# Hybrid decoder layer on eight cores: first products of each row block from rounded parts alone, halves of the weights rounded apart, scale and shift on ScalarE, root from the sum in PSUM

## The chip, the cores and the metric

The kernel runs on the 8 cores of one Trainium2 chip. Every core computes the first feed-forward block whole (all 512 tokens) and, after that, its own part of the layer; no core waits for another. The metric is the device time of the slowest core in microseconds (us). Before the change the median of 3 runs is 593.03 us (592.28 to 593.12).

## The reference

```python
h = modulate(rms_norm(x, norm_ffn1), sh1, sc1)          # h * (1 + scale) + shift
x = x + 0.5 * gt1 * ((silu(h @ w_gate) * (h @ w_up)) @ w_down)
h = modulate(rms_norm(x, norm_mix), sh2, sc2)
x = x + gt2 * hybrid_mixer(h, ...)
h = modulate(rms_norm(x, norm_ffn2), sh3, sc3)
x = x + 0.5 * gt3 * swiglu(h, ...)
y = rms_norm(x, norm_final)
# mod = silu(c) @ ada_w + ada_b gives the nine rows sh1, sc1, gt1, ...
# x is 512 x 1024, the feed-forward width is 2816, all in float32
```

Only the opening is touched by the change: the first norm, its shift and scale, and the first four of 22 weight blocks of gate and up.

## The kernel before, in words

**Three products for one.** A float32 product is made of three products of rounded operands: each operand is split in a rounded part ("hi") and a rest ("lo"), and TensorE adds hi*hi, hi*lo and lo*hi in one PSUM bank (`mm3`, lines 1144 to 1146). ScalarE rounds (it copies to the rounded type), VectorE subtracts to get the rest.

**The opening.** x lies transposed, as 8 row blocks k of 128 channels by 512 tokens. The sum of squares over channels comes from TensorE into bank 7 (line 1187, semaphore `ss_done`). VectorE makes the variance of it (`variance`, line 704), ScalarE the reciprocal root (`root_of`, line 504), VectorE one step of Newton on it (`rstd_m2`, lines 710 to 712), and TensorE spreads the factor over the partitions (line 1162, bank 6).

**One row block k** then needs, in this order:

- VectorE: two sums over 1024 elements, the scale and the shift of the 128 channels (`pro_sum(k, 1)`, `pro_sum(k, 0)`, line 744). Their rows come by DMA into three buffers `ada_pro`.
- GpSimd: it adds the bias to the scale, multiplies by the gain, and adds the bias to the shift (lines 428 to 432).
- VectorE: x times scale times factor (`norm_block`, line 732), which writes `tmpA`.
- ScalarE: that plus the shift, rounded: the hi part of h (`norm_hi`, line 495).
- ScalarE: the hi part of the 128 x 1024 lead weights of this row block (`lead_part`, line 522). VectorE: their rest (`lead_part`, line 763).
- VectorE: the rest of h (`norm_lo`, line 739).
- TensorE: 24 matmuls of 128x512 (4 weight blocks `LEAD`, gate or up half f, 3 products) into all 8 banks.

VectorE goes through its steps in one fixed order for every k: the two sums, `norm_block`, `lead_part`, `norm_lo`. ScalarE's order before is: `norm_hi` of block k, then the rounding of the lead weights of block k + 1. Row block 0 is treated apart on TensorE: its eight hi*hi products come first (line 1209), and the sixteen others after them (lines 1214, 1215).

**What sets the order.** Every engine's program is written out by hand; waits are on semaphores. All loads are issued by the SyncE queue in one order: x, the first scale and shift rows, and then lead weights and rows of scale and shift in turn; a row load into a buffer that was used waits for its sum. After these the loads of the weight blocks 4 and up follow; each waits for a buffer that TensorE must have finished with (`slot_used`).

**After the opening** TensorE takes the weight blocks 4 to 21 (48 matmuls each), then the down projection, then the mixer and the second feed-forward. Weight block 4 needs its own split: `hi(LEAD)` on ScalarE (line 488) and `lo(LEAD)` on VectorE (line 699), each behind the last row block's work on its engine.

## Time and profile before

| | us |
|---|---|
| median of 3 runs | 593.03 (592.28 to 593.12) |
| the profiled execution | 593.66 |
| its span, slowest core (core 1) | 591.9 |
| spans of the 8 cores | 589.2 to 591.9 |
| TensorE busy in the span | 573.4 (97%) |
| VectorE / ScalarE / GpSimd busy | 312.2 / 167.9 / 72.6 |

The span runs from the first to the last instruction of a core; the time of the execution is 1.76 us longer. Times in rows are counted from the span's start. A matmul's busy time is longer than its distance to the next one, as matmuls are pipelined: the distance is what adds up. An engine's idle time stands in brackets, with what ended it.

### The profile page before, as it was taken

To read this page: it belongs to the slowest core of one execution; us is meant where nothing else is said; L and a number is where in the kernel's file an instruction comes from. 1 tells how busy PE (TensorE), PEld (TensorE's weight loads), DVE (VectorE), ACT (ScalarE), POOL (GpSimd) and SP (SyncE) were. 2 spreads that over 40 slices of the span, in tenths; PEclk is the share of its full clock that TensorE was granted. 3 is DMA by queue.
4 is the path that set the end of the run, shared out by engine and by line. 5 is a ranking of instruction groups with operands and counts; after the bars stand their busy time and mean duration, and the time that the engine had idled before them with its cause. 6 is when DMAs were issued, how large, how long until landed. Compare 5 with 4: busy or idle time off the path is not lost.

```text
span 591.9 us, 7374 instructions; the slowest of 8 cores (589.2 to 591.9 us)
## 1 busy us (share of the span) xinstructions
PE 573.4 (97%) x3090; PEld 447.7 (76%) x3090; DVE 312.2 (53%) x466; ACT 167.9 (28%) x206; POOL 72.6 (12%) x115
## 2 busy tenths in 40 slices
PE   5899999999999999999999999999999999999994
PEld 3688888888888888888888889996678868643453
DVE  3899766556565366475454236454335778340111
ACT  5434432232322142143122214224034342120011
POOL 0123011111111011111100000005960000000000
PEclk9999999999999999999999999999999999999998
DMA  7999367757757657666652229478999779999992
GB/s 215 325 326 335 99 208 228 228 192 230 241 180 233 208 193 231 216 209 235 224 185 104 92 87 307 156 252 274 321 325 320 255 239 322 341 340 345 345 324 106
DMA packets 26914, 141.97 MB, mean 240 GB/s; under 512 B 3153, under 2 KB 3537, under 8 KB 16770
## 3 DMA queue, kind: packets, MB, share of 16 engines
q1 hardware_dynamic: 18818, 112.14, 58.5%
q0 software_dynamic: 8064, 29.36, 14.5%
q8 instruction: 24, 0.39, 0.3%
q14 instruction: 8, 0.07, 0.0%
HBM read 141.23 MB, written 0.26 MB: 239 GB/s over the span
## 4 chain that ended last, share of the span: by engine, by line
PE 87%; DMA 9%; DVE 2%; SPq 1%; ACT 0%; issue 0%; DVEq 0%; ACTq 0%
PE bank L1144 24%; PE bank L1145 24%; PE bank L1146 24%; PE bank L1285 8%; DMA rawy<-in_w_stream 6%; DMA lead<-in_w_stream 3%; PE bank L1299 2%; PE bank L1473 1%; PE bank L1393 1%; PE bank L1361 1%; PE bank L1322 1%; DVE h L739 1%; PE bank L1372 0%; DVE tmpA L732 0%; PE bank L1490 0%
## 5 line engine op out<-in xcount | busy, mean ns | idle before, releaser
L1144 PE MATMUL bank<-h,whi_lo 128*128 128x512 f32 (+2 forms) x336 | 127.1, 378 | 0.1
L1145 PE MATMUL bank<-h,whi_lo 128*128 128x512 f32 (+2 forms) x336 | 126.5, 376 | 0.0
L1146 PE MATMUL bank<-h,raw_lo 128*128 128x512 f32 x288 | 112.0, 389 | 0.0
L744 DVE SCALAR_TENSOR_TENSOR ada_ring<-ada_ring,c_row 128x1024 f32<-128x1024 f32 x56 | 67.8, 1222 | 74.7 <-DMA ada_ring<-in_ada_t 74.7
L699 DVE TENSOR_TENSOR raw_lo<-raw,whi_lo 128x2048 fp32r<-128x2048 f32 (+1 forms) x32 | 71.1, 2224 | 56.7 <-ACT whi_lo L488 56.7
L488 ACT ACTIVATE whi_lo<-raw 128x2048 fp32r<-128x2048 f32 (+1 forms) x32 | 59.5, 1859 | 105.5 <-DMA raw<-in_w_stream 102.1
L1144 PE MATMUL bank<-hid,whi_lo 128*128 128x512 f32 (+1 forms) x220 | 76.4, 347 | 0.0
L1145 PE MATMUL bank<-hid,whi_lo 128*128 128x512 f32 (+1 forms) x220 | 76.2, 347 | 0.0
L1146 PE MATMUL bank<-hid,raw_lo 128*128 128x512 f32 (+1 forms) x220 | 76.2, 347 | 0.0
L1144 PEld LDWEIGHTS bank<-h,whi_lo 128*128 128x128 f32 x336 | 63.2, 188 | 12.6 <-issue 1.1
L1145 PEld LDWEIGHTS bank<-h,whi_lo 128*128 128x128 f32 x336 | 63.2, 188 | 11.2
L1146 PEld LDWEIGHTS bank<-h,raw_lo 128*128 128x128 f32 x288 | 54.1, 188 | 11.1
L436 POOL DMA_DIRECT2D ada_ring<-in_ada_t x56 | 29.9, 534 | 219.3 <-DVE ada_ring L744 219.3
L1144 PEld LDWEIGHTS bank<-hid,whi_lo 128*128 128x128 f32 x220 | 41.7, 189 | 5.2
L1146 PEld LDWEIGHTS bank<-hid,raw_lo 128*128 128x128 f32 x220 | 41.7, 189 | 5.2
L1145 PEld LDWEIGHTS bank<-hid,whi_lo 128*128 128x128 f32 x220 | 41.7, 189 | 5.1
L544 ACT ACTIVATE hid<-tmpB 128x512 fp32r<-128x512 f32 x22 | 13.5, 633 | 98.4 <-DVE tmpB L808 98.4
L1144 PE MATMUL bank<-whi_lo,h 128*128 128x256 f32 (+2 forms) x104 | 32.0, 308 | 1.1 <-DVE xT L1012 1.1
L1146 PE MATMUL bank<-whi_lo,h 128*128 128x256 f32 (+2 forms) x104 | 31.1, 299 | 0.0
L1144 PE MATMUL bank<-h,lead_hi 128*128 128x512 f32 x56 | 21.9, 390 | 1.3 <-DVE h L739 1.3
L1144 PEld LDWEIGHTS bank<-whi_lo,h 128*128 128x128 f32 x104 | 19.7, 189 | 3.0 <-DVE xT L1012 1.4
L1145 PE MATMUL bank<-h,lead_hi 128*128 128x512 f32 x56 | 21.8, 389 | 0.0
(296 smaller groups left out, 757.2 us busy)
## 6 DMA issues: line engine op xcount, KB each, us to landing
raw<-in_w_stream SPq DMA_DIRECT2D x41, 1024.0 KB, 8.0
ada_ring<-in_ada_t POOLq DMA_DIRECT2D x56, 512.0 KB, 5.6
rawz<-in_w_stream SPq DMA_DIRECT2D x8, 1024.0 KB, 10.8
rawy<-in_w_stream SPq DMA_DIRECT2D x8, 1024.0 KB, 12.0
ada_pro<-in_ada_t SPq DMA_DIRECT2D x7, 1024.0 KB, 13.5
rawx<-in_w_stream SPq DMA_DIRECT2D x7, 1024.0 KB, 9.6
lead<-in_w_stream SPq DMA_DIRECT2D x8, 512.0 KB, 14.1
whi<-in_w_stream SPq DMA_DIRECT2D x4, 1024.0 KB, 19.2
```

Of the source, the lines that this page charges most:

```text
L436: pool.dma_start(ada_ring[:, s % 2, :], ada_t[(2 * KC + s) * P:(2 * KC + s + 1) * P, :]).then_inc(ada_landed[s % 2], 16)
L488: act.activation(hi_of(n), raw_of(n), ACT.Copy).then_inc(split_hi, 1)
L544: act.activation(hid1[:, 0, 2 * i + f, :], tmpB[:, f, :], ACT.Copy).then_inc(hid_hi_ready, 1)
L699: dve.tensor_tensor(lo_of(n), raw_of(n), hi_of(n).bitcast(F32), ALU.subtract).then_inc(split_done, 1)
L739: dve.scalar_tensor_tensor(out=h[:, 1, k, t_], in0=tmpA[:, k % 2, t_], scalar=mod[:, c0:c0 + 1], in1=h[:, 0, k, t_].bitcast(F32), op0=ALU. ...
L744: return dve.scalar_tensor_tensor(out=w_, in0=w_, scalar=1.0, in1=c_row[:, :], op0=ALU.mult, op1=ALU.mult, accum_out=mod[:, at:at + 1])
L1144: pe.matmul(out_, a[0], b[0], start=first, stop=False)
L1145: pe.matmul(out_, a[0], b[1], start=False, stop=False)
L1146: return pe.matmul(out_, a[1], b[0], start=False, stop=last)
L1285: last = pe.matmul(banks[bank][s * OWN:(s + 1) * OWN, 0:w_], src[:, k, :], raw_of(n)[:, c0:c0 + w_], start=k == k_first, stop=k == k_last)
L1299: last = pe.matmul(banks[(0, 5)[h]][s * OWN:(s + 1) * OWN, 0:HALF], src[:, k, :], raw_of(n)[:, c0:c0 + HALF], start=k == 0, stop=k == nk - 1)
L1322: last = pe.transpose(banks[bank][:, f * P:(f + 1) * P], src[:, (f0 + f) * P:(f0 + f + 1) * P], ident)
```

## The change

- TensorE: for row blocks 1 to 7 too, the eight hi*hi products are issued first. They wait for the hi part of h and for the first half of the rounded lead weights (`lead_first`); from weight block 2 on for the second half (`lead_rounded`). The sixteen others wait, as all 24 did before, for both rests.
- ScalarE: the rounding of the lead weights of row blocks 1 to 7 is two instructions of 128x512. The first stands ahead of `norm_hi` of the same block, the second behind it.
- ScalarE makes scale and shift (`lead_scale`, `lead_shift`), one instruction each; GpSimd's three instructions a block are gone. GpSimd's first load for the later rows waits for all eight shift sums.
- The root is taken by ScalarE straight from the sum in PSUM; VectorE's variance step is gone, and its Newton step reads the sum from PSUM too.
- VectorE's order of work for a row block is as it was.

```diff
@@ gpsimd
-            pool.wait_ge(gain_ready, 2)
-            for k in range(KC):
-                pool.wait_ge(scale_summed, k + 1)
-                pool.tensor_tensor(scale_a[:, 0, k:k + 1], mod[:, KC + k:KC + k + 1], cols[:, C_B + KC + k:C_B + KC + k + 1], ALU.add).then_inc(pro_added, 1)
...
-                pool.tensor_tensor(mod[:, k:k + 1], mod[:, k:k + 1], cols[:, C_B + k:C_B + k + 1], ALU.add).then_inc(pro_ready, 1)
+            pool.wait_ge(pro_summed, KC)
@@ scalar
+            def lead_scale(k):
+
+                act.wait_ge(scale_summed, k + 1)
+                act.activation(scale_a[:, 0, k:k + 1], mod[:, KC + k:KC + k + 1], ACT.Identity, scale=gain_1[:, k:k + 1],
+                               bias=cols[:, C_B + KC + k:C_B + KC + k + 1]).then_inc(scale_ready, 1)
+
+            def lead_shift(k):
+
+                act.wait_ge(pro_summed, k + 1)
+                act.activation(mod[:, k:k + 1], mod[:, k:k + 1], ACT.Identity, bias=cols[:, C_B + k:C_B + k + 1]).then_inc(pro_ready, 1)
+                act.wait_ge(pro_ready, k + 1)
...
+            act.wait_ge(ss_done, 1)
+            act.activation(first_norm[:, 2, :], banks[7][:, 0:TB], ACT.Abs_reciprocal_sqrt, scale=1.0 / D, bias=eps).then_inc(root_ready, 1)
+            lead_scale(0)
+            act.wait_ge(lead_landed[0], 16)
+            act.activation(lead_hi[:, 0, :], lead_raw[:, 0, :], ACT.Copy).then_inc(lead_rounded, 1)
+            lead_shift(0)
+            norm_hi(0, 0)
+            act.activation(tmpB[:, 0, :], banks[6][:, :], ACT.Copy).then_inc(rstd_copied, 1)
+            for k in range(1, KC):
+                lead_scale(k)
                 act.wait_ge(lead_landed[k], 16)
-                act.activation(lead_hi[:, k, :], lead_raw[:, k, :], ACT.Copy).then_inc(lead_rounded, 1)
-
-            root_of(0, first_norm[:, 2, :], first_norm[:, 0, :])
-            lead_part(0)
-            for k in range(KC):
-                act.wait_ge(pro_ready, k + 1)
+                act.activation(lead_hi[:, k, 0:T], lead_raw[:, k, 0:T], ACT.Copy).then_inc(lead_first, 1)
+                lead_shift(k)
                 norm_hi(0, k)
-                if k == 0:
-                    act.activation(tmpB[:, 0, :], banks[6][:, :], ACT.Copy).then_inc(rstd_copied, 1)
-                if k + 1 < KC:
-                    lead_part(k + 1)
+                act.activation(lead_hi[:, k, T:D], lead_raw[:, k, T:D], ACT.Copy).then_inc(lead_rounded, 1)
@@ vector
-            variance(0, first_norm[:, 0, :], banks[7][:, 0:TB])
-            rstd_m2(0, *(first_norm[:, j, :] for j in (1, 2, 3, 0)), ready=rstd_ready)
+            dve.wait_ge(root_ready, 1)
+            root, work = first_norm[:, 2, :], first_norm[:, 3, :]
+            step(dve.tensor_tensor(work, root, root, ALU.mult))
+            step(dve.scalar_tensor_tensor(out=work, in0=banks[7][:, 0:TB], scalar=D * EPS, in1=work, op0=ALU.add, op1=ALU.mult))
+            dve.scalar_tensor_tensor(out=first_norm[:, 1, :], in0=work, scalar=-3.0 * D, in1=root, op0=ALU.add, op1=ALU.mult).then_inc(rstd_ready, 1)
@@ tensor
             for k in range(1, KC):
+                pe.wait_ge(lead_first, k)
+                pe.wait_ge(h_hi_ready, k + 1)
+                for n in range(LEAD):
+                    if n == 2:
+                        pe.wait_ge(lead_rounded, k + 1)
+                    for f in range(2):
+                        pe.matmul(gate_up_bank(n, f), w(n, k * 256 + f * P, P)[0], h1[:, 0, k, :], start=False, stop=False)
                 pe.wait_ge(lead_split, k + 1)
                 pe.wait_ge(h_ready, k + 1)
                 for n in range(LEAD):
-                    last = gate_up(n, k)
+                    for f in range(2):
+                        pe.matmul(gate_up_bank(n, f), w(n, k * 256 + f * P, P)[0], h1[:, 1, k, :], start=False, stop=False)
+                        last = pe.matmul(gate_up_bank(n, f), w(n, k * 256 + f * P, P)[1], h1[:, 0, k, :], start=False, stop=k == KC - 1)
```

ScalarE's queue before, from row block 0's hi part of h to row block 2's (`lead_hi<-lead` is the rounding of lead weights, `h<-tmpA,mod` is `norm_hi`):

```order
L495 ACTIVATE h<-tmpA,mod 128x512 [waits t_ready,pro_ready]
L530 ACTIVATE tmpB<-bank 128x512
L522 ACTIVATE lead_hi<-lead 128x1024 [waits lead_landed1]
L495 ACTIVATE h<-tmpA,mod 128x512 [waits t_ready,pro_ready]
L522 ACTIVATE lead_hi<-lead 128x1024 [waits lead_landed2]
```

The same stretch of ScalarE's queue after:

```order
L488 ACTIVATE h<-tmpA,mod 128x512 [waits t_ready,pro_ready]
L532 ACTIVATE tmpB<-bank 128x512
L514 ACTIVATE scale_a<-mod,cols,gain 128x1 [waits scale_summed]
L536 ACTIVATE lead_hi<-lead 128x512 [waits lead_landed1]
L520 ACTIVATE mod<-mod,cols 128x1 [waits pro_summed]
L488 ACTIVATE h<-tmpA,mod 128x512 [waits t_ready,pro_ready]
L539 ACTIVATE lead_hi<-lead 128x512
L514 ACTIVATE scale_a<-mod,cols,gain 128x1 [waits scale_summed]
```

Columns 512 to 1023 of a block's lead weights (L539) were rounded ahead of that block's `norm_hi`, and are now rounded behind it.

VectorE's queue after, from the sums of row block 2 on (`lead_lo` is `lead_part`, `h<-tmpA,mod,h` is `norm_lo`; before, these rows are the same but for line numbers):

```order
L751 SCALAR_TENSOR_TENSOR ada_pro,mod<-ada_pro,c_row 128x1024 [waits pro_landed2] x2
L739 SCALAR_TENSOR_TENSOR tmpA<-xT,scale_a,tmpB 128x512 [waits h_ready,scale_ready]
L770 TENSOR_TENSOR lead_lo<-lead,lead_hi 128x1024 [waits lead_rounded]
L746 SCALAR_TENSOR_TENSOR h<-tmpA,mod,h 128x512 [waits h_hi_ready]
L751 SCALAR_TENSOR_TENSOR ada_pro,mod<-ada_pro,c_row 128x1024 [waits pro_landed0] x2
```

Nothing moved here; what `lead_rounded` waits for did.

TensorE's queue before, at the passage from row block 0 to row block 1:

```order
L1214 MATMUL bank<-h,lead_hi 128x512
L1215 MATMUL bank<-h,lead_lo 128x512
L1144 MATMUL bank<-h,lead_hi 128x512 [waits h_ready,lead_split]
L1145 MATMUL bank<-h,lead_hi 128x512
L1146 MATMUL bank<-h,lead_lo 128x512
```

And after:

```order
L1227 MATMUL bank<-h,lead_lo 128x512
L1235 MATMUL bank<-h,lead_hi 128x512 [waits h_hi_ready,lead_first]
L1235 MATMUL bank<-h,lead_hi 128x512 x3
L1235 MATMUL bank<-h,lead_hi 128x512 [waits lead_rounded]
L1235 MATMUL bank<-h,lead_hi 128x512 x3
L1240 MATMUL bank<-h,lead_hi 128x512 [waits h_ready,lead_split]
L1241 MATMUL bank<-h,lead_lo 128x512
```

Eight of a block's 24 matmuls now stand ahead of the wait for the rests, behind waits of their own.

## Rows read from the trace of the kernel before

**Rows 1.** The page: busy time by engine, and the chain that ended last by engine.
```profile
PE 573.4 (97%) x3090; PEld 447.7 (76%) x3090; DVE 312.2 (53%) x466; ACT 167.9 (28%) x206; POOL 72.6 (12%) x115
...
PE 87%; DMA 9%; DVE 2%; SPq 1%; ACT 0%; issue 0%; DVEq 0%; ACTq 0%
```

**Rows 2.** Stretches of core 1: busy time (instructions) by engine, granted clock, DMA share, GB/s.
```profile
0.00:10.00 10.00, 4.02 (x5) 1.50 (x6) 1.24 (x5) 3.73 (x5) 0.19 (x4) 1.00 0.71 178
28.00:66.00 38.00, 38.00 (x168) 31.48 (x169) 33.43 (x47) 16.57 (x20) 9.87 (x20) 1.00 0.93 306
66.00:376.00 310.00, 310.00 (x1465) 260.85 (x1464) 170.08 (x209) 85.15 (x81) 28.57 (x54) 1.00 0.61 197
...
585.00:592.00 7.00, 1.78 (x14) 1.44 (x12) 2.72 (x10) 1.59 (x7) 0.00 (x0) 0.76 0.11 37
```

**Rows 3.** Timeline of TensorE: start, duration; row blocks 0, 1 and weight block 4.
```profile
20.94 2.08 PE L1209 MATMUL bank<-h,lead_hi 128*128 128x512 f32 x8 [0.53 <-ACT h L495]
...
27.97 0.47 PE L1144 MATMUL bank<-h,lead_hi 128*128 128x512 f32 x1 [1.30 <-DVE h L739]
...
66.14 0.39 PE L1144 MATMUL bank<-h,whi_lo 128*128 128x512 f32 x1
```

**Rows 4.** Timeline of VectorE, one row block in full and the next one's start.
```profile
30.45 0.75 DVE L732 SCALAR_TENSOR_TENSOR tmpA<-xT,scale_a,tmpB 128x512 f32<-128x512 f32 x1 [0.34 <-POOL scale_a L430]
31.12 1.22 DVE L763 TENSOR_TENSOR lead_lo<-lead,lead_hi 128x1024 fp32r<-128x1024 f32 x1
...
32.92 1.22 DVE L744 SCALAR_TENSOR_TENSOR ada_pro<-ada_pro,c_row 128x1024 f32<-128x1024 f32 x1
...
35.21 0.08 DVE L744 DVE_READ_ACCUMULATOR ada_pro<-ada_pro,c_row 128x1 f32 x1
35.63 0.75 DVE L732 SCALAR_TENSOR_TENSOR tmpA<-xT,scale_a,tmpB 128x512 f32<-128x512 f32 x1 [0.34 <-POOL scale_a L430]
```

**Rows 5.** Timeline of ScalarE in row blocks 1, 2 and 7.
```profile
24.84 1.06 ACT L522 ACTIVATE lead_hi<-lead 128x1024 fp32r<-128x1024 f32 x1 [3.55 <-DMA lead<-in_w_stream]
...
31.30 0.73 ACT L495 ACTIVATE h<-tmpA,mod 128x512 fp32r<-128x512 f32 x1 [1.29 <-DVE tmpA L732]
...
57.20 0.72 ACT L495 ACTIVATE h<-tmpA,mod 128x512 fp32r<-128x512 f32 x1 [2.35 <-DVE tmpA L732]
57.83 1.90 ACT L488 ACTIVATE whi_lo<-raw 128x2048 fp32r<-128x2048 f32 x1
```

**Rows 6.** ScalarE by line and shape: busy, mean ns, idle before.
```profile
L544 ACT ACTIVATE hid<-tmpB 128x512 fp32r<-128x512 f32 x22 | 13.5, 633 | 98.4 <-DVE tmpB L808 98.4
```

**Rows 7.** Timeline of VectorE in row block 1.
```profile
25.93 1.23 DVE L763 TENSOR_TENSOR lead_lo<-lead,lead_hi 128x1024 fp32r<-128x1024 f32 x1 [0.69 <-ACT lead_hi L522]
27.08 0.75 DVE L739 SCALAR_TENSOR_TENSOR h<-tmpA,mod,h 128x512 fp32r<-128x512 f32 x1
```

**Rows 8.** Timeline of VectorE and ScalarE from the sum of squares on.
```profile
16.85 0.16 DVE L704 TENSOR_SCALAR first_norm<-bank 128x4 f32<-128x4 f32 x1
...
17.04 0.20 ACT L504 ACTIVATE first_norm<-first_norm 128x4 f32<-128x4 f32 x1 [0.75 <-DVE first_norm L704]
...
17.35 0.16 DVE L710 TENSOR_TENSOR first_norm<-first_norm 128x4 f32<-128x4 f32 x1 [0.34 <-ACT first_norm L504]
...
19.24 0.75 DVE L732 SCALAR_TENSOR_TENSOR tmpA<-xT,scale_a,bank 128x512 f32<-128x512 f32 x1 [0.19 <-PE bank L1162]
```

**Rows 9.** Core 3: its span and clock, and its TensorE at row block 1.
```profile
core 3: 591.9 us, clock 0.994
...
29.39 0.47 PE L1144 MATMUL bank<-h,lead_hi 128*128 128x512 f32 x1 [0.52 <-DVE h L739]
```

**Rows 10.** VectorE at weight block 4, ScalarE at the first gate.
```profile
59.77 2.29 DVE L699 TENSOR_TENSOR raw_lo<-raw,whi_lo 128x2048 fp32r<-128x2048 f32 x1 [0.86 <-ACT whi_lo L488]
...
62.26 1.09 ACT L539 ACTIVATE tmpA<-bank 128x512 f32<-128x512 f32 x2 [1.22 <-PE bank L1146]
```

**Rows 11.** What the load queue waited for: total us, times, longest.
```profile
SPq L383 <- PE bank L1146: 373.5, 40, 33.6
```

More of the change, by code:

```diff
@@ L235, in build @@
         tail_done, tail_updated, pro_ready, c_landed = sem("tail_done"), sem("tail_updated"), sem("pro_ready"), sem("c_landed")
-        gain_ready, pro_added = sem("gain_ready"), sem("pro_added")
+        gain_ready, lead_first = sem("gain_ready"), sem("lead_first")
         first_rows, scale_summed, scale_ready = [sem(f"first_rows{j}") for j in range(2)], sem("scale_summed"), sem("scale_ready")
@@ L424, in _ @@
         def _(pool):
-            pool.wait_ge(gain_ready, 2)
-            for k in range(KC):
-                pool.wait_ge(scale_summed, k + 1)
-                pool.tensor_tensor(scale_a[:, 0, k:k + 1], mod[:, KC + k:KC + k + 1], cols[:, C_B + KC + k:C_B + KC + k + 1], ALU.add).then_inc(pro_added, 1)
-                pool.wait_ge(pro_added, k + 1)
-                pool.tensor_tensor(scale_a[:, 0, k:k + 1], scale_a[:, 0, k:k + 1], gain_1[:, k:k + 1], ALU.mult).then_inc(scale_ready, 1)
-                pool.wait_ge(pro_summed, k + 1)
-                pool.tensor_tensor(mod[:, k:k + 1], mod[:, k:k + 1], cols[:, C_B + k:C_B + k + 1], ALU.add).then_inc(pro_ready, 1)
+            pool.wait_ge(pro_summed, KC)
             for s in range(N_ADA):
@@ L502, in root_of @@
             def root_of(r, dst, var):
-                act.wait_ge(var_ready, r + 1)
+                act.wait_ge(var_ready, r)
                 act.activation(dst, var, ACT.Abs_reciprocal_sqrt).then_inc(root_ready, 1)
-            act.wait_ge(eps_ready, 1)
             act.wait_ge(c_landed, 16)
@@ L518, in _ @@
             act.activation(tail_norm[:, 1, :], ones_ident[:, 0:TB], ACT.Abs_reciprocal_sqrt)
-            def lead_part(k):
-                act.wait_ge(lead_landed[k], 16)
-                act.activation(lead_hi[:, k, :], lead_raw[:, k, :], ACT.Copy).then_inc(lead_rounded, 1)
-            root_of(0, first_norm[:, 2, :], first_norm[:, 0, :])
-            lead_part(0)
-            for k in range(KC):
-                act.wait_ge(pro_ready, k + 1)
+            def lead_scale(k):
[6 more added lines that the diff above has]
+                act.wait_ge(pro_ready, k + 1)
+            act.wait_ge(gain_ready, 2)
+            act.wait_ge(eps_ready, 1)
+            act.wait_ge(ss_done, 1)
[8 more added lines that the diff above has]
+                lead_scale(k)
+                act.wait_ge(lead_landed[k], 16)
+                act.activation(lead_hi[:, k, 0:T], lead_raw[:, k, 0:T], ACT.Copy).then_inc(lead_first, 1)
+                lead_shift(k)
                 norm_hi(0, k)
-                if k == 0:
-                    act.activation(tmpB[:, 0, :], banks[6][:, :], ACT.Copy).then_inc(rstd_copied, 1)
-                if k + 1 < KC:
-                    lead_part(k + 1)
+                act.activation(lead_hi[:, k, T:D], lead_raw[:, k, T:D], ACT.Copy).then_inc(lead_rounded, 1)
             hi(LEAD)
@@ L704, in variance @@
                 dve.tensor_scalar(var, ss, 1.0 / D, EPS, ALU.mult, ALU.add).then_inc(var_ready, 1)
-                dve.wait_ge(var_ready, r + 1)
+                dve.wait_ge(var_ready, r)
             def rstd_m2(r, dst, root, work, var, ready=None):
@@ L766, in _ @@
             dve.tensor_scalar(eps, ones_ident[:, 0:1], EPS, None, ALU.mult).then_inc(eps_ready, 1)
-            dve.tensor_scalar(gain_1[:, :], cols[:, C_G:C_G + KC], -0.5, None, ALU.mult).then_inc(gain_ready, 1)
-            dve.tensor_scalar(cols[:, C_B + KC:C_B + 2 * KC], cols[:, C_B + KC:C_B + 2 * KC], 1.0, None, ALU.add).then_inc(gain_ready, 1)
+            dve.tensor_scalar(gain_1[:, :], cols[:, C_G:C_G + KC], -0.5 / D, None, ALU.mult).then_inc(gain_ready, 1)
+            dve.wait_ge(gain_ready, 1)
+            lift = cols[:, C_B + KC:C_B + 2 * KC]
+            dve.scalar_tensor_tensor(out=lift, in0=lift, scalar=1.0, in1=gain_1[:, :], op0=ALU.add, op1=ALU.mult).then_inc(gain_ready, 1)
             for k in range(1, KC):
```

## The prediction

> **What bounds the kernel now.** I read the page first: TensorE is busy for 97% of the span and 87% of the chain that ended last is its own work [rows 1]. A share over the whole span says nothing of the opening, so next comes the view by stretches: from 28 to 66 us TensorE is busy for all 38.00 us, from 66 to 376 for all 310.00 [rows 2]. Once TensorE has begun row block 1 it does not wait again until the first feed-forward block is done. So the opening is worth one number: the moment at which TensorE leaves row block 7 and takes weight block 4, now 66.14 [rows 3]. What moves this moment moves all that follows.
>
> The timeline of TensorE shows how 66.14 comes about. It begins row block 0 at 20.94, waits 1.30 us for VectorE at 27.97, and then issues 7 x 24 = 168 matmuls in 66.14 - 27.97 = 38.17 us, 0.227 us each, 5.45 us a row block [rows 3]. Behind it VectorE makes a row block in 35.63 - 30.45 = 5.18 us [rows 4]. The margin is thin: VectorE is 0.27 us a block faster than TensorE, and its block holds one pause, the 0.34 us in which it waits for GpSimd's scale [rows 4]. Any wait over 0.27 us that the change puts into VectorE's block makes VectorE the bound of the opening. ScalarE has long pauses (2.35 us ahead of its last `norm_hi` [rows 5]), and they are what the change wants to use.
>
> **Part 1, the root.** The variance step and its handover go: ScalarE's root starts at 17.04 behind VectorE's step at 16.85 [rows 8], so 0.19 us. The new root reads PSUM with a scale and a bias, and no row shows just that; its bounds are 0 (it takes all back) and 0.35 (17.04 to 17.35 falls to nothing, too). I take 0.19. `norm_block(0)` starts at 19.24 - 0.19 = 19.05 and TensorE at 20.75 [rows 3, 8].
>
> **Part 2, scale and shift on ScalarE.** The scale is ready while VectorE sums the shift rows, so the 0.34 us wait goes [rows 4]. The accumulator read stands at 35.21 and `norm_block` at 35.63, so between 0.34 and 0.42 is won a block; I take 0.38. Two small ScalarE instructions a block (0.20 us each, by the root's row [rows 8]) lie in its pauses. GpSimd's first loads start a few us later, for sums that VectorE reaches only behind weight block 5; nothing waits for them.
>
> **Part 3, the second half of the rounding, which decides.** VectorE's order is unchanged: `norm_block(k)`, `lead_part(k)`, `norm_lo(k)`. `lead_part(k)` takes the rest of all 1024 columns and so waits for both halves. Before, the rounding was done while VectorE summed, and `lead_part` started 31.12 - 30.45 = 0.67 us after `norm_block` [rows 4]. Now the second half stands behind `norm_hi(k)` on ScalarE, and `norm_hi(k)` waits for `norm_block(k)` of the very same block. Counted from the start N of `norm_block(k)`:
>
> - `norm_hi` starts at N + 0.85 (31.30 - 30.45) [rows 4, 5];
> - the next ScalarE instruction starts 0.63 later (57.83 - 57.20) [rows 5];
> - 128x512 rounded from SBUF takes 0.63 [rows 6];
> - VectorE starts 0.03 behind it (25.93 against 24.84 + 1.06) [rows 5, 7].
>
> That is N + 2.14 in place of N + 0.67, 1.47 us in which VectorE stands still. Behind it on VectorE queue `norm_lo(k)`, for which TensorE waits, and the two sums of the next block. The new block of VectorE: 5.18 - 0.38 + 1.47 = 6.27 us, against TensorE's 5.45. VectorE becomes the bound by 0.82 us a block.
>
> **Part 4, eight products early.** They fill TensorE while it waits for the rests, but remove none of its work. `lead_part` takes 1.15 (27.08 - 25.93) and TensorE starts 0.89 behind `norm_lo` (27.97 - 27.08) [rows 3, 7], so the sixteen others start at N + 2.14 + 1.15 + 0.89 = N + 4.18 and end 16 x 0.227 = 3.64 later, at N + 7.82. The eight can start when `norm_hi` is through (0.73 [rows 5], and some 0.1 for the handover), at N + 1.7, and end at N + 3.5: a gap of 0.66. The next block's eight start at N + 6.27 + 1.7, another gap of 0.15. Both gaps make the 0.82. So the early products save what TensorE waited for at row block 1, and later only keep the delay from being larger.
>
> **The sum on core 1.** `norm_block(0)` at 19.05; the sums of block 1 start 2.47 later (32.92 - 30.45) at 21.52, and `norm_block(1)` 2.33 after that (35.25 - 32.92) at 23.85 [rows 4]. The lead weights of block 1 land at 24.84 [rows 5], as late as before, since the load queue is full there. First half to 25.47, shift, `norm_hi` at 25.63, second half 26.26 to 26.89, `lead_part` at 26.92, next sums 1.80 later (32.92 - 31.12 [rows 4]) at 28.72, `norm_block(2)` at 31.05. Five more blocks of 6.27: `norm_block(7)` at 62.40. TensorE is through at 62.40 + 7.82 = 70.22, where it was through at 66.14: 4.08 us later. Later lead weights are no limit: block 2's rounding ended at 31.30 - 1.29 = 30.01 and block 7's at 57.20 - 2.35 = 54.85 [rows 5], ahead of 31.05 and 62.40.
>
> Core 3 is as slow as core 1 and waits only 0.52 us at row block 1 [rows 9]. Without the late landing, the same steps give `norm_block(7)` at 23.85 + 6 x 6.27 = 61.47, through at 69.29, against 66.14 - (1.30 - 0.52) = 65.36: 3.93 later. I take 4.0 for the slowest core.
>
> **Does it carry to the end?** TensorE is busy without a gap until 376 [rows 2], and the load queue waited 373.5 us for matmuls of line 1146, in 40 waits [rows 11]: the loads hang on TensorE's progress and shift with it. The next late thing is the split of weight block 4. ScalarE starts it at 62.40 + 0.85 + 1.26 = 64.5, for 1.90 [rows 5]; VectorE's rest takes 2.29 [rows 10] and ends at 68.8, needed at 70.22. The first gate's table load and two Silu end near 68.9 (before, both Silu were done at 63.35 [rows 10]). Both fit with some 1.3 us to spare.
>
> The profiled execution took 593.66 us, 1.76 beyond its span; with 4.0 it is 597.7. It stands 0.63 above the median of the runs, so I forecast 597.0.
>
> **Bounds.** The second half: 0.53 (half of the 1.06 of the whole [rows 5]) to 1.06 (no saving by halving), which over six blocks is -0.6 to +2.6. Part 2: 0.2 either way. Part 1: -0.2 to +0.2. The likeliest case alone: 595.8 to 598.8.
>
> **The rivals.**
>
> *It does what it says (7%).* If VectorE kept under 5.45 us a block, TensorE would win its wait at row block 1 and the earlier start: 1.30 + 0.19 = 1.5 us on core 1, 0.52 + 0.19 = 0.7 on core 3, so 592.3. For it: TensorE had two waits in this stretch and both get cover. Against it: `lead_part` would have to start within 0.67 + 0.27 + 0.38 = 1.32 us of `norm_block`, and the steps above make 2.14. From that point on it turns into a loss. The Trainium skill (Perfetto Trace Analysis, Optimization Strategy) advises finding the gaps of the most contended engine and making what they wait for start sooner; by occupancy that is TensorE, and by this rule one would expect this gain. The trace shows a second engine 5% behind the first, which the rule of one engine passes over.
>
> *The delay is absorbed later (6%).* 9% of the last chain is DMA [rows 1]. If the last loads were set by bandwidth from a moment that does not hang on TensorE, a part of the 4 us would vanish: half of it gives 595. Against it, rows 11.
>
> *Weight block 4 is late as well (3%).* If landings or the table load use up the 1.3 us and 1 to 2 us more, 598.5.
>
> *The clock falls (2%).* TensorE's pauses of 0.66 and 0.15 us could lower its granted clock to the 1.2 GHz level. Each matmul would take twice 0.227; if it held for the lead blocks, up to 38 us more, 635. Against it: from 0 to 10 us TensorE was busy for 4.02 of 10 us and the clock stayed at 1.00; it fell to 0.76 only where it was busy for 1.78 of 7 [rows 2]. The new stretch would be busy for 87%. The Trainium skill (TensorE: Matmul & The Clock Gate, the second HAM failure mode) reports a kernel whose short pauses between groups of matmuls made the clock swing between its two levels; by that rule this case would be likelier, by the rows it is not.
>
> **Chances and range.** The likeliest case has 82%. What a measurement of this kernel can tell from no change is about 0.2%, 1.2 us. Faster 7%; same 4% (the first rival at its smallest, or most of the delay absorbed); slower 89%. The range of 594.6 to 599.2 takes in half of the absorbed case and a costlier second half.
>
> **What would show it.** Right: VectorE idle about 1.4 us ahead of each `lead_part` of blocks 1 to 7, ended by the rounding on ScalarE; the wait for the scale gone; `norm_block` starts 6.2 to 6.3 us apart; on TensorE two short waits a block, and weight block 4 starting near 70. Wrong: starts 5.45 us apart or less, or weight block 4 at 70 with an end that did not move.

## The result, and the profile after

The changed kernel took 598.91 us (median of 6 runs, 596.20 to 661.33), the kernel before it 593.08 (592.16 to 594.55). The ratio is 1.0077 with a 95% interval of 1.0057 to 1.0097, which is 4.6 us more (3.4 to 5.8); disturbed runs such as the one of 661.33 are left out of such comparisons, and of the mean spans and shares given with the experiments. The same kernel measured again (below) gave 1.0066. Forecast were 597.0 us and a range of 594.6 to 599.2. The profiled execution took 596.74 us with a span of 595.0, against 593.66 and 591.9.

Page of the changed kernel, busy time and last chain:

```profile
PE 577.8 (97%) x3090; PEld 449.0 (75%) x3090; DVE 311.2 (52%) x465; ACT 173.7 (29%) x229; POOL 63.1 (11%) x91
...
PE 81%; DMA 7%; DVE 7%; ACT 2%; issue 2%; SPq 0%; DVEq 0%; ACTq 0%
```

Against [rows 1] ScalarE has 23 instructions and 5.8 us more, GpSimd 24 fewer. VectorE's share of the last chain went from 2% to 7% with nearly the same work (311.2 us busy against 312.2): it now sits on the path that sets the end.

VectorE on core 6, the slowest, one row block (start, duration, then idle time ahead and what ended it):

```profile
31.94 0.75 DVE L739 SCALAR_TENSOR_TENSOR tmpA<-xT,scale_a,tmpB 128x512 f32<-128x512 f32 x1
34.06 1.22 DVE L770 TENSOR_TENSOR lead_lo<-lead,lead_hi 128x1024 fp32r<-128x1024 f32 x1 [1.37 <-ACT lead_hi L539]
35.20 0.74 DVE L746 SCALAR_TENSOR_TENSOR h<-tmpA,mod,h 128x512 fp32r<-128x512 f32 x1
...
38.15 0.75 DVE L739 SCALAR_TENSOR_TENSOR tmpA<-xT,scale_a,tmpB 128x512 f32<-128x512 f32 x1
```

One block shows what the cost is made of. Against [rows 4] the 0.34 us wait for GpSimd ahead of `norm_block` is gone, and 1.37 us of waiting for the second half stand ahead of `lead_part`. The block is 38.15 - 31.94 = 6.21 us long, where it was 5.18. The wait of 1.37 stands ahead of `lead_part` in all seven blocks of this core, and its six distances from `norm_block` to `norm_block` are 6.21 to 6.22.

ScalarE in the same block:

```profile
30.91 0.39 ACT L514 ACTIVATE scale_a<-mod,cols,gain 128x1 f32<-128x1 f32 x1 [3.10 <-DVE ada_pro L751]
31.20 0.62 ACT L536 ACTIVATE lead_hi<-lead 128x512 fp32r<-128x512 f32 x1
32.06 0.29 ACT L520 ACTIVATE mod<-mod,cols 128x1 f32<-128x1 f32 x1 [0.24 <-DVE ada_pro L751]
32.78 0.72 ACT L488 ACTIVATE h<-tmpA,mod 128x512 fp32r<-128x512 f32 x1 [0.43 <-DVE tmpA L739]
33.41 0.61 ACT L539 ACTIVATE lead_hi<-lead 128x512 fp32r<-128x512 f32 x1
```

The second half waits for nothing but its turn behind `norm_hi`, and `norm_hi` waits for VectorE's `norm_block` at 31.94. ScalarE stands idle for 3.10 us a block and yet holds VectorE up: the pause lies ahead of the work, not behind it.

TensorE on core 6, in row block 4 and at weight block 4:

```profile
46.08 2.06 PE L1235 MATMUL bank<-h,lead_hi 128*128 128x512 f32 x8
48.52 0.47 PE L1240 MATMUL bank<-h,lead_hi 128*128 128x512 f32 x1 [0.38 <-DVE h L746]
...
70.89 0.39 PE L1156 MATMUL bank<-h,whi_lo 128*128 128x512 f32 x1
```

Where [rows 2] had 38.00 us busy of 38, TensorE now stops in each row block from block 2 on, between the eight early products and the sixteen others. Weight block 4, at 66.14 on core 1 [rows 3], starts at 68.75 there. Over the eight cores it went from between 65.5 and 67.6 us to between 68.0 and 70.9, 3.1 us later on average; on the core where it comes last, from 67.56 (core 3) to 70.89 (core 6), 3.3 later, against a span 3.1 longer. From 66 to 376 us TensorE of core 6 is busy for 309.64 of 310.00 us, on the other seven cores for 309.94 or more, so the delay is carried on; the spans of the eight cores are 3.2 us longer on average.

The opening of core 6 (timeline of ScalarE, TensorE and VectorE) shows something that I had not forecast:

```profile
2.68 1.05 ACT L500 ACTIVATE ada_ring<-ada_ring 1x1024 f32<-1x1024 f32 x1 [0.67 <-DMA ada_ring<-in_c_row]
...
13.34 1.15 ACT L505 ACTIVATE tmpA<-xT 128x512 f32<-128x512 f32 x2 [1.09 <-DMA xT<-in_xt]
...
4.64 3.78 PE L1190 MATMUL bank<-ada_ring,ones_ident 1*128 1x512 f32 x4 [4.64 <-DMA ones_ident<-in_ones]
...
14.11 0.67 PE L1185 MATMUL bank<-xT 128*128 128x256 f32 x2 [0.87 <-ACT tmpA L505]
15.63 1.59 PE L1199 MATMUL bank<-ones_ident,tmpB 128*128 128x1 f32 x8 [0.85 <-DVE tmpB L782]
...
20.98 0.75 DVE L739 SCALAR_TENSOR_TENSOR tmpA<-xT,scale_a,bank 128x512 f32<-128x512 f32 x1 [1.63 <-PE bank L1174]
```

The view by stretches of that core (busy time and instructions by engine, granted clock, DMA share, GB/s):

```profile
17.00:19.00 2.00, 2.00 (x7) 1.64 (x7) 1.29 (x4) 1.48 (x3) 0.00 (x0) 0.50 0.95 319
19.00:21.00 2.00, 2.00 (x10) 1.98 (x9) 0.37 (x3) 0.29 (x1) 0.00 (x0) 0.50 1.04 373
```

The rows of the timeline that answer to them in the kernel before, core 6:

```profile
4.96 1.05 ACT L508 ACTIVATE ada_ring<-ada_ring 1x1024 f32<-1x1024 f32 x1 [1.00 <-DVE x_room L766]
...
6.16 3.75 PE L1178 MATMUL bank<-ada_ring,ones_ident 1*128 1x512 f32 x4 [6.16 <-ACT ada_ring L508]
9.84 5.14 PE L1173 MATMUL bank<-xT 128*128 128x256 f32 x14
15.97 1.02 PE L1187 MATMUL bank<-ones_ident,tmpB 128*128 128x1 f32 x8 [1.00 <-DVE tmpB L773]
...
19.43 0.75 DVE L732 SCALAR_TENSOR_TENSOR tmpA<-xT,scale_a,bank 128x512 f32<-128x512 f32 x1 [0.19 <-PE bank L1162]
```

The first Silu (the row of `ada_ring` on ScalarE) started at 4.96 behind the wait for `eps`; now it starts at 2.68. The change moved that wait to ScalarE's root, and with it the whole front end. TensorE starts 1.5 us earlier, runs out of squares earlier (the last part of x had only just landed: ScalarE waited 1.09 us for it until 13.34), pauses for 0.87 and 0.85 us, and its granted clock then stands at 0.50, the 1.2 GHz level, from 16 to some 22.7 us. The eight products of L1199 take 1.59 us, not 1.02. So this core loses, behind an earlier start, 1.55 us at `norm_block(0)` (20.98 against 19.43). Core 1 of the same execution kept its clock and gained: its `norm_block(0)` is at 18.83, against 19.24 [rows 8]. The pause alone does not decide which core falls: core 6 of the kernel before had one of 1.00 us at the same place, as the row above shows, and cores 2 and 7 of the changed kernel have one of 1.00 too, and all three kept their clock.

### The profile page after: what moved, and what is told of

Its sections match the earlier page's. It is cut to its first block, busy times and chain, and to the rows that moved or that the text cites. A ratio compares the mean times of both kernels' runs of the same rounds, so it can differ in the third digit from the quotient of the medians.

```text
span 595.0 us, 7377 instructions; the slowest of 8 cores (592.0 to 595.0 us)
## 1 busy us (share of the span) xinstructions
PE 577.8 (97%) x3090; PEld 449.0 (75%) x3090; DVE 311.2 (52%) x465; ACT 173.7 (29%) x229; POOL 63.1 (11%) x91
## 4 chain that ended last, share of the span: by engine, by line
PE 81%; DMA 7%; DVE 7%; ACT 2%; issue 2%; SPq 0%; DVEq 0%; ACTq 0%
PE bank L1156 22%; PE bank L1158 22%; PE bank L1157 21%; PE bank L1306 7%; DMA rawy<-in_w_stream 5%; DVE ada_pro L751 3%; PE bank L1320 2%; DMA xT<-in_xt 2%; DVE h L746 1%; DVE tmpA L739 1%; PE bank L1494 1%; PE bank L1414 1%; ACT h L488 1%; PE bank L1382 1%; ACT lead_hi L539 1%
## 5 line engine op out<-in xcount | busy, mean ns | idle before, releaser
L751 DVE SCALAR_TENSOR_TENSOR ada_ring<-ada_ring,c_row 128x1024 f32<-128x1024 f32 x56 | 67.5, 1221 | 65.5 <-DMA ada_ring<-in_ada_t 65.4
L1156 PEld LDWEIGHTS bank<-h,whi_lo 128*128 128x128 f32 x336 | 63.2, 188 | 12.4 <-issue 1.0
L1157 PEld LDWEIGHTS bank<-h,whi_lo 128*128 128x128 f32 x336 | 63.2, 188 | 11.3
L1240 PE MATMUL bank<-h,lead_hi 128*128 128x512 f32 x56 | 22.3, 399 | 2.0 <-DVE h L746 2.0
L1241 PE MATMUL bank<-h,lead_lo 128*128 128x512 f32 x56 | 21.9, 390 | 0.0
```

The lines of the kernel that those rows point to most:

```text
L751: return dve.scalar_tensor_tensor(out=w_, in0=w_, scalar=1.0, in1=c_row[:, :], op0=ALU.mult, op1=ALU.mult, accum_out=mod[:, at:at + 1])
L1156: pe.matmul(out_, a[0], b[0], start=first, stop=False)
L1157: pe.matmul(out_, a[0], b[1], start=False, stop=False)
L1240: pe.matmul(gate_up_bank(n, f), w(n, k * 256 + f * P, P)[0], h1[:, 1, k, :], start=False, stop=False)
L1241: last = pe.matmul(gate_up_bank(n, f), w(n, k * 256 + f * P, P)[1], h1[:, 0, k, :], start=False, stop=k == KC - 1)
```

## The experiments

Runs of one kernel scatter by more than the effects of its small parts. Beside the median and the ratio to the kernel before I therefore give the mean span of the cores whose granted clock over the run was 0.997 or more ("full clock"), and the share of cores below it. The kernel before, in 78 runs beside these: 589.3 us, share 0.14. The medians are of all runs. The row of e2 takes in all six of its runs and has no ratio.

| kernel | median us | ratio (95%) | full-clock cores us | share below |
|---|---|---|---|---|
| changed | 598.9 | 1.0057 to 1.0097 | 592.7 | 0.35 |
| changed, again (e4) | 596.8 | 1.0047 to 1.0086 | 591.9 | 0.30 |
| e1 second half ahead | 592.0 | 0.9966 to 0.9999 | 587.6 | 0.34 |
| e2 before, second half behind | 617.6 | none | 597.9 | 0.83 |
| e3 before, rounded parts first | 592.4 | 0.9972 to 0.9999 | 588.4 | 0.14 |
| e5 a sum in between | 592.4 | 0.9977 to 1.0003 | 588.5 | 0.26 |
| e6 e1 and a warming product | 590.8 | 0.9951 to 0.9980 | 587.6 | 0.05 |
| e8 before, Silu early | 593.7 | 0.9987 to 1.0015 | 588.4 | 0.36 |
| e9 before, scale on ScalarE | 592.7 | 0.9987 to 1.0019 | 588.9 | 0.14 |
| e10 changed, Silu late | 596.1 | 1.0046 to 1.0082 | 592.9 | 0.04 |
| e11 changed and a warming product | 597.6 | 1.0054 to 1.0099 | 592.6 | 0.10 |
| e12 before and a warming product | 592.2 | 0.9986 to 1.0012 | 589.4 | 0.02 |
| e13 e6 and one product more | 590.9 | 0.9963 to 0.9990 | 587.7 | 0.06 |

**The half that decides.** e1 takes the changed kernel and puts the second half back ahead of `norm_hi`; e4 is the changed kernel itself.

```diff
                 act.activation(lead_hi[:, k, 0:T], ...).then_inc(lead_first, 1)
+                act.activation(lead_hi[:, k, T:D], ...).then_inc(lead_rounded, 1)
                 lead_shift(k)
                 norm_hi(0, k)
-                act.activation(lead_hi[:, k, T:D], ...).then_inc(lead_rounded, 1)
```

> The changed kernel, with one instruction moved back: the second half of the rounding stands ahead of norm_hi of its block, right behind the first half. Theory (VectorE stood still behind the second half): the 1.37 us wait ahead of each lead_part is gone, VectorE makes a block in 4.8 us, TensorE is the bound again at 5.45, weight block 4 starts at 64.5 to 65.5 in place of 68 to 71, and the time is 592.0 to 592.5, 0.6 to 1.2 under the kernel before. Rival 1 (the small ScalarE instructions and the root from PSUM cost the time): it stays at 596 or more. Rival 2 (issuing the rounded products first costs the time, by its waits or by a falling clock): 595 or more, with pauses of TensorE in blocks 1 to 7.

> The changed kernel once more, beside the others on the same chip. Theory: 597 to 598.5, 3.9 to 5 us over the kernel before. Its undisturbed runs spread from 596.2 to 599.0 so far; if the granted clock in the opening makes this spread, then in each run the slowest core is one with a mean clock of 0.993 or less, and cores at 0.997 or more lie 2 to 4 us under it.

VectorE on core 1 of e1, two blocks:

```profile
27.98 0.75 DVE L739 SCALAR_TENSOR_TENSOR tmpA<-xT,scale_a,tmpB 128x512 f32<-128x512 f32 x1
28.65 1.21 DVE L770 TENSOR_TENSOR lead_lo<-lead,lead_hi 128x1024 fp32r<-128x1024 f32 x1
...
32.74 0.74 DVE L739 SCALAR_TENSOR_TENSOR tmpA<-xT,scale_a,tmpB 128x512 f32<-128x512 f32 x1
```

No wait ahead of `lead_part`, and a block of 4.76 us. TensorE has no wait left after row block 0 and reaches weight block 4 at 63.2 to 64.7 us on the cores that kept their clock. One moved line turns 0.7% slower into 0.2% faster (upper end of the interval 0.9999), and full-clock cores from 592.3 (mean of the two measurements) to 587.6: 4.7 us. Beside the kernel before (589.3) that parts into +3.0 for the changed kernel and -1.7 for its other parts. The share of cores below full clock stays as high (0.34), so the median gains less than those cores: cores 0 and 6 of e1's profile fell to a granted clock of 0.50 between 15 and 24 us, behind pauses of 2.11 and 2.49 us for the last part of x, and reached weight block 4 only at 67.5 and 68.9. The changed kernel itself came out at 596.8 in e4, under the 597 to 598.5 that I had expected, and in two of its five compared runs the slowest core had a mean clock of 0.996 or 0.997, not 0.993 or less.

**The half alone, in the kernel before.** e2 splits the rounding there and changes nothing else.

```diff
                 norm_hi(0, k)
...
+                    act.activation(lead_hi[:, k, T:D], lead_raw[:, k, T:D], ACT.Copy).then_inc(lead_rounded, 1)
...
-                    lead_part(k + 1)
+                    act.wait_ge(lead_landed[k + 1], 16)
+                    act.activation(lead_hi[:, k + 1, 0:T], lead_raw[:, k + 1, 0:T], ACT.Copy)
```

> The kernel before, with this part of the change alone: the rounding of blocks 1 to 7 in halves, the second half behind norm_hi of its block. Products, scale, shift and root as before. Theory: VectorE's block is 5.18 + 1.44 = 6.62 us, and without the early products TensorE does all 24 behind the rests, so weight block 4 starts near 73.5 to 74 (before 65.5 to 67.6) and the time is 599 to 602, worse than the whole change. Rival 1 or 2 (another part costs the time): 593 to 594.

VectorE and TensorE on core 0 of e2, and its stretch from 30 to 34 us:

```profile
31.34 0.75 DVE L735 SCALAR_TENSOR_TENSOR tmpA<-xT,scale_a,tmpB 128x512 f32<-128x512 f32 x1 [0.34 <-POOL scale_a L430]
33.45 1.23 DVE L766 TENSOR_TENSOR lead_lo<-lead,lead_hi 128x1024 fp32r<-128x1024 f32 x1 [1.37 <-ACT lead_hi L532]
...
37.98 0.75 DVE L735 SCALAR_TENSOR_TENSOR tmpA<-xT,scale_a,tmpB 128x512 f32<-128x512 f32 x1 [0.34 <-POOL scale_a L430]
...
28.86 0.47 PE L1147 MATMUL bank<-h,lead_hi 128*128 128x512 f32 x1 [1.98 <-DVE h L742]
...
48.78 0.47 PE L1147 MATMUL bank<-h,lead_hi 128*128 128x512 f32 x1 [0.95 <-DVE h L742]
...
30.00:34.00 4.00, 4.00 (x13) 3.11 (x12) 2.29 (x4) 1.76 (x3) 1.37 (x3) 0.57 1.02 353
```

Stretches of core 3 of e2:

```profile
40.00:80.00 40.00, 39.59 (x147) 31.42 (x146) 29.29 (x37) 15.49 (x22) 6.99 (x14) 0.81 0.61 188
...
120.00:200.00 80.00, 80.00 (x310) 66.57 (x309) 40.95 (x51) 19.72 (x19) 8.47 (x16) 0.83 0.62 192
200.00:400.00 200.00, 200.00 (x974) 169.52 (x973) 103.79 (x128) 52.68 (x48) 15.34 (x29) 1.00 0.62 192
```

Without the early products both waits (1.37 and 0.34) stand in one block of 6.64 us (37.98 - 31.34). On the four cores whose clock did not fall to 0.81 in the profiled run (0, 1, 6 and 7; see below), weight block 4 starts at 74.3 to 74.7 and the spans are 596.7 to 598.7, 7.4 to 9.4 over the kernel before; the eight spans at full clock in the six runs have a mean of 597.9, which is +8.6 against +3.0 in the changed kernel. That is the mechanism, at more than twice its price.

The time of 617 to 618 us in all six runs is not that price. On four cores of the profiled run (2, 3, 4 and 5) the granted clock stood at 0.81 from 34 until 193 us, although TensorE had long had no pause left, and their spans are 614.6 to 616.4. The matmuls show it too: core 3 does 147 in its 39.59 busy us from 40 to 80, while core 0 does 154 in 35.77. By its mean clocks the same fall came, with no change at all, in 4 executions of the kernel before beside the 78 above (616.67 to 678.42 us, down to 0.81 over the whole run on up to four cores), and in the 661.33 of the changed kernel. So the 617 to 618 us do not measure the half that stands behind. In e2 it came in six of six, on two or four cores. Why so often I cannot say, and no other run here tests it. The Trainium skill (TensorE: Matmul & The Clock Gate, Seeing it yourself) describes a third clock level of 13/16, which a current limit sets for a whole die once three of its cores run dense matmuls. The value fits the 0.81; the rest agrees in part only, since in the profiled run two cores of each die showed it and two did not, and in the profile of the kernel before all eight run dense matmuls for 310 us at 1.00.

The fall that the prediction had priced, to the 1.2 GHz level, came in e2 as well, in a kernel other than the one predicted: behind TensorE's wait of 1.98 us ahead of row block 1 the granted clock of core 0 was 0.57 from 30 to 34 us, and on cores 1 and 7 it stood at 0.50 from 30 to 33. Core 6, with the same wait of 1.98, kept 1.00. It cost nothing there, as VectorE was the bound: weight block 4 starts at 74.27 on core 0 and at 74.32 on core 6.

**A sum in between.** e5 fills VectorE's stall in the changed kernel with a sum of the next block.

```diff
                 norm_block(0, k, tmpB[:, 0, :])
+                if k + 1 < KC:
+                    pro_sum(k + 1, 1)
                 lead_part(k)
                 norm_lo(h1, 0, k)
```

> The changed kernel, rounding where the change put it, with VectorE's order altered: the sum for the scale of block k + 1 stands between norm_block(k) and lead_part(k) and covers the pause. Theory: VectorE's block is 6.21 - 1.15 = 5.07 us, under TensorE's 5.45, the wait ahead of lead_part shrinks from 1.37 to about 0.3 us, the pauses of TensorE go, and the time falls under the kernel before: 591.5 to 592.8, as with the rounding moved back. Rival (the half behind norm_hi costs in another way than by VectorE's pause): 595 or more.

VectorE's block on core 1 is 5.07 us long (35.52 - 30.45; one of the later ones 5.31, with another wait), the wait of 1.37 shrinks to 0.2 or nothing except in block 7, which has no next sum, and the cores are back at 588.5. That is 0.9 above e1, and two rows of core 1 show a new wait that bears on it:

```profile
26.36 1.23 DVE L751 SCALAR_TENSOR_TENSOR ada_pro<-ada_pro,c_row 128x1024 f32<-128x1024 f32 x1 [1.83 <-DMA ada_pro<-in_ada_t]
...
29.54 0.47 PE L1242 MATMUL bank<-h,lead_hi 128*128 128x512 f32 x1 [1.29 <-DVE h L746]
```

In block 1 the sum, now due earlier, waits 1.83 us for its row to land, and TensorE 1.29 behind it. In blocks 2 to 6 the stall is filled, and TensorE has no other wait until weight block 4. The stall was the cost; that it ended on ScalarE's rounding did not matter, only that nothing stood in its place.

**The other parts alone, each in the kernel before.** e3 puts the rounded products of a block first on TensorE, e9 puts scale and shift on ScalarE, e8 moves the wait for `eps` behind the first Silu:

```diff
-            act.wait_ge(eps_ready, 1)
             act.wait_ge(c_landed, 16)
             act.activation(c_first, c_first, ACT.Silu).then_inc(cact_ready, 1)
...
+            act.wait_ge(eps_ready, 1)
             root_of(0, first_norm[:, 2, :], first_norm[:, 0, :])
```

The core of e3's edit, and then of e9's, whose lines are those of the change itself:

```diff
             for k in range(1, KC):
+                pe.wait_ge(lead_rounded, k + 1)
+                pe.wait_ge(h_hi_ready, k + 1)
+                for n in range(LEAD):
+                    for f in range(2):
+                        pe.matmul(gate_up_bank(n, f), w(n, k * 256 + f * P, P)[0], h1[:, 0, k, :], start=False, stop=False)
                 pe.wait_ge(lead_split, k + 1)
...
-                pool.tensor_tensor(scale_a[:, 0, k:k + 1], scale_a[:, 0, k:k + 1], gain_1[:, k:k + 1], ALU.mult).then_inc(scale_ready, 1)
...
+                act.activation(scale_a[:, 0, k:k + 1], mod[:, KC + k:KC + k + 1], ACT.Identity, scale=gain_1[:, k:k + 1],
+                               bias=cols[:, C_B + KC + k:C_B + KC + k + 1]).then_inc(scale_ready, 1)
```

> The kernel before, with this part of the change alone: the eight products of rounded parts first in blocks 1 to 7 (they wait for the whole rounding). Theory: TensorE's wait at row block 1 (0.5 us on most cores, 1.3 where the weights land late) is filled and nothing is added: 0.3 to 0.9 us faster, 592.2 to 592.8. Rival 2 (this order costs): 594 to 597, with pauses at every block or a granted clock below 1.00 between 30 and 66 us.

> The kernel before, with scale and shift on ScalarE alone; root, rounding and products as before. Theory: VectorE's block falls from 5.18 to about 4.8 us, but TensorE is the bound at 5.45 and only its wait at row block 1 loses some 0.4 us: 0.2 to 0.5 us faster, hard to tell from no change. Rival 1 (the small ScalarE instructions cost): slower, with waits of VectorE for ScalarE's scale.

> The kernel before, with one wait moved: ScalarE waits for eps not ahead of the first Silu but ahead of the root. In the changed kernel Silu started at 2.7 us in place of 5.0, and the sum of squares began 0.5 to 1.3 us earlier on cores at full clock, more than the root alone can give. Theory: this wait is where that came from, so Silu near 2.7, the sum at 15.0 to 15.5 in place of 16.0, weight block 4 at 65 in place of 65.6, 0.5 to 1.0 us faster: 592.0 to 592.6. Rival (the new root gives it): no change, sum at 16.0.

Weight block 4 starts at 64.8 to 65.2 in e3 (-0.8), 65.1 to 65.5 in e9 (-0.4) and 64.4 to 65.0 in e8 (-1.0), each on cores that kept their clock; such cores of the kernel before are near 65.6. The full-clock cores say -0.9, -0.4 and -0.9. Of this only e3's part reaches the time of the run, and hardly (upper end of the interval 0.9999). In e8, which missed the expected 592.0 to 592.6, the share of cores below full clock is 0.36 and the ratio 1.0001: cores 1, 3 and 5 of its profile ran at a granted clock near 0.72 from 18 to 24 us and reached weight block 4 at 65.9 to 67.1. The time is that of the slowest of eight cores, and an earlier front end that makes another core stumble gives the slowest nothing.

**The changed kernel without the earlier Silu.** e10:

```diff
+            act.wait_ge(eps_ready, 1)
             act.wait_ge(c_landed, 16)
...
-            act.wait_ge(eps_ready, 1)
             act.wait_ge(ss_done, 1)
```

> The changed kernel, with ScalarE waiting for eps ahead of the first Silu again, as in the kernel before. So far: cores with a mean clock of 0.997 or more take 589.3 us before and 592.3 after the change; the share of cores under 0.997 is 13% before, 33% after, and 36% with the earlier Silu alone, where the full-clock cores gained 0.9 us and the median did not move. Theory (the earlier Silu lets TensorE run out of warming products and pause, and the clock falls more often): full-clock cores at 593 to 593.3, share of cores under 0.997 back to 10 to 20%, median 596.3 to 597.3. Rival (the pauses of TensorE in blocks 1 to 7 lower the clock): the share stays at 30% or more and the median rises to 598 or more.

TensorE at weight block 4 on cores 1 and 6 of e10:

```profile
69.45 0.39 PE L1156 MATMUL bank<-h,whi_lo 128*128 128x512 f32 x1
...
69.23 0.39 PE L1156 MATMUL bank<-h,whi_lo 128*128 128x512 f32 x1
```

Silu is back at 4.9 to 5.2, `norm_block(0)` at 19.2 to 19.5, and all eight cores start weight block 4 between 69.17 and 69.45, 3.7 after the 65.6 of the kernel before. The share of low-clock cores is 0.04, less than expected. The full-clock cores are slower than in the changed kernel (592.9 against 592.3), the median is not (596.1 against 596.8 and 598.9). This is the kernel that my sum had described, and it comes close to the 3.9 to 4.1 of the sum: +3.7 at weight block 4, +3.6 on full-clock cores, +3.8 in the time.

**Warming products.** Four more, as a cover for the pauses ahead of the sum of squares: e11 in the changed kernel, e12 in the kernel before, e6 in e1, e13 in e6 with one further.

```diff
-            for k in range(KC - 1):
+            for k in range(KC):
...
+                if k == 6:
+                    warm(0, 1)
```

The last two lines are those of e13 alone.

> The changed kernel, with the one more warming product ahead of the sum of squares. With both halves ahead of norm_hi this product took the share of cores under 0.997 from 34% to 5%. Theory: the same here, share under 10%, full-clock cores at 592.0 to 592.6, median 595 to 596: what the stall of VectorE costs without the clock's part, 2.5 to 3 us. Rival (the clock falls for the pauses in blocks 1 to 7): the share stays near 30% and the median at 597 or more.

> The kernel before, with the one more warming product alone. Theory: the share of cores under 0.997 falls from 13% to 5% or less, full-clock cores stay at 589.3, median 592.0 to 592.5, 0.3 to 0.8 us faster. Rival (the product delays the sum, and its gain elsewhere was luck): 593 or more.

> The kernel with both halves rounded ahead of norm_hi, and one more warming product on TensorE, for the last square, in the pause ahead of the sum of squares. Theory of the opening's clock: the cores that fell to half clock between 15 and 24 us (cores 0 and 6 in the last profile, 3.6 to 5 us behind the others at weight block 4) had paused by 2.1 and 2.5 us while the last part of x was late; the new product stands behind that pause, so it can't prevent those falls, and may only end the short pauses of 0.85 to 1.0: 591 to 592.5, no change beside 592.0, cores at half clock still there. Rival (the short pause ahead of the sum is what lets the clock fall): no core under 0.995, 588 to 590.

> The kernel with both halves ahead and the one more warming product, with a second one that waits for nothing, ahead of the seventh square's. Theory: where x lands late it shortens the pause, elsewhere it delays the sum by up to 0.8 us; full-clock cores 587.6 to 588.2, share under 0.997 near 0, median 590.3 to 591.2, no clear gain over one product (590.7). Rival (pauses by late landings are what is left of the spread): 589.5 to 590.

The recorded share of low clock falls every time (0.35 to 0.10, 0.14 to 0.02, 0.34 to 0.05), but the time does not follow as the theory had it: e11 missed the expected 595 to 596, e12 is no faster than the kernel before, and e6 and e1 have overlapping intervals. For e6 I had expected that the product could not prevent the falls, and no change of the time. The timeline of TensorE in e6, first core 5, the slowest there, then core 1:

```profile
17.98 1.71 PE L1199 MATMUL bank<-ones_ident,tmpB 128*128 128x1 f32 x8
...
16.42 1.02 PE L1199 MATMUL bank<-ones_ident,tmpB 128*128 128x1 f32 x8 [0.20 <-DVE tmpB L782]
```

And the stretch of core 5 in which its row lies:

```profile
17.00:19.00 2.00, 2.00 (x9) 1.68 (x8) 1.66 (x3) 1.02 (x2) 0.00 (x0) 1.00 1.02 342
```

Core 5 takes 1.71 us for eight products that take 1.02 on core 1, the pace of a lower clock, while the record of its clock says 1.00. The same stands in core 5 of e11 (1.70 us, and weight block 4 at 71.63). So at least on these two cores it is the record that shows no low clock, and not the pace of the products, and whether the warming product helps at all stays open. That e6 beats both kernels does not: its ratio is 0.9965, at most 0.9980. Of the versions run it is the best, with e1 and e13 close behind.

## Why the prediction was right, and which steps were not

The sign, the mechanism and the place hold; that the size fits so well is in part luck, as told under the slowest core. VectorE idles ahead of each `lead_part` (forecast about 1.4, measured 1.37), the scale's wait is gone, the blocks are 6.21 us apart (forecast 6.27, and 6.2 to 6.3 as the mark), and the delay carries to the end. e1, e2 and e5 show the cause from three sides. These steps need correcting:

- **Part 3** held almost to the hundredth: `lead_part` at N + 2.12, forecast N + 2.14. The half took 0.61 to 0.62, forecast 0.63.
- **Part 2**: I priced the two small instructions at 0.20 each by the root's row. They took 0.39 and 0.29. It cost nothing, as ScalarE idled 3.10 us a block. The Trainium skill (ScalarE: Activation LUTs, What ACT_TABLE_LOAD costs) adds some 93 ns for each operand of one value per partition. The two durations agree with that: the scale has two such operands, the shift one.
- **Part 1**: from the sum of squares to `norm_block(0)` it was 3.45 us and is 3.32 to 3.35 where the clock held. The root saves 0.10 to 0.13, not 0.19.
- **The step that was missed** stands in the same part: that the wait for `eps` moves from ahead of the first Silu to the root. I had counted the root's saving only, and `norm_block(0)` at 19.05; on core 1 it came at 18.83. Full-clock cores gain 0.6 to 0.9 us by it (592.9 in e10 against 592.3, 588.4 in e8 against 589.3), others lose more than that to the clock. That the falls come with the earlier Silu is shown by the shares (0.14 to 0.36 in e8, 0.30 and 0.35 back to 0.04 in e10); by which step between the two is not.
- **The landing at 24.84**: I held that block 1's lead weights would land as late as before. On core 1 they did not hold anything up: their first half was rounded at 23.05, `norm_block(2)` started at 29.81 and not 31.05, `norm_block(7)` at 60.87 and not 62.40. That is why weight block 4 came 2.6 later there, not 4.08. It ended N + 7.88 after `norm_block(7)`, forecast N + 7.82: the chain behind was right, its start was not.
- **Part 4**: I had forecast two waits of TensorE a block, 0.66 and 0.15. The trace of core 6 reports one, of 0.21 in block 2 and 0.36 to 0.38 behind it. Counted from start to start it is larger: 48.52 - 46.08 = 2.44 for eight products that need 8 x 0.227 = 1.82, a gap of 0.62. Of the 0.76 by which the block exceeds TensorE's 5.45, 0.14 is left for all other starts, and no second wait stands there.
- **The slowest core.** I took core 3's and core 1's shifts and 4.0 for the slowest. Core 3 was slow for another reason than its short wait at row block 1: in the kernel before, its granted clock stood at the 1.2 GHz level in the opening, as this stretch shows.

```profile
19.00:21.00 2.00, 2.00 (x10) 1.77 (x9) 1.31 (x3) 1.06 (x1) 0.19 (x1) 0.50 1.08 352
```

Its `norm_block(0)` stood at 21.43 and its weight block 4 at 67.56 (29.39 + 38.17 by [rows 9] and [rows 3]), where the prediction writes 65.36, which is core 1's time with core 3's wait. In the changed kernel it kept its clock, and weight block 4 came 0.8 later there, not 3.93. The slowest core became another one, core 6, by its clock: weight block 4 came 5.3 later there, while the seven others shifted by 0.8 to 3.9. The time of 4.6 more (3.4 to 5.8), and 3.9 on the second measurement, holds the 4.0; but in the changed kernel it is made of some 3 us of stall and of lost clock on the slowest core, which the sum does not have. That these came to about 4 together is luck. Without the earlier Silu it is made as I had summed it (e10, 3.8).

- **Bounds.** The bounds that the prediction lists add up to 596.0 to 600.0 around 597.0, not to 595.8 to 598.8. The measured 598.91 lies in both the stated range and this one.
- **The rivals.** "It does what it says" is out: it would have needed `lead_part` within N + 1.32. Absorption is out on average: weight block 4 came 3.1 later and the spans are 3.2 longer, on core 6 5.3 and 5.5; single cores differ by up to 1 us either way (core 1: 2.6 and 1.6). Weight block 4 was not late: its split on VectorE ended at 69.2 and was needed at 70.89. The clock did not fall in the row blocks of the changed kernel (1.00 on all eight cores of the profile from 25 to 376 us); in e2 it did, to both levels. It fell ahead of the row blocks, where the prediction had not looked.

## What to carry to other kernels

Work handed to an engine with much idle time still costs if it stands behind an instruction that waits for the engine it serves: count from the start of that round trip, not from the idle share. When two engines are within 5% of each other, a wait added to the second is paid in every round by what exceeds the margin; put other work of that engine into the wait (e5), or move the handed work ahead of the round trip (e1). And when a wait is moved, list everything that was queued behind it at its old place as well: what starts earlier may run dry and lose its clock.
